# Four products instead of six for 16 gate columns, and a gate scan behind another evacuation

**Profile.** How to read it: one execution, slowest core, us unless ns; L and a number is a source line. 1 busy time by engine, 2 the same in 40 slices (tenths; PEclk the granted TensorE clock), 3 DMA queues, 4 the chain that set the end, 5 groups by cost and what they waited for, 6 DMA issues and landing times.

```text
span 1284.1 us, 24797 instructions
## 1 busy us (share of the span) xinstructions
PE 1229.3 (96%) x9677; PEld 1193.1 (93%) x9677; DVE 814.2 (63%) x1174; ACT 262.0 (20%) x514; POOL 700.0 (55%) x565
## 2 busy tenths in 40 slices
PE   6978999999999999999999998999999999999995
PEld 6966799999999999999999985799999999999995
DVE  6988477777777732116544688666877887872221
ACT  3015332111111110002111165422112112110002
POOL 6732257556656666665644432156665665566661
PEclk9989999999999999999999999899999999999998
DMA  6311123222223232233222310132222222323221
GB/s 211 116 58 34 36 67 99 82 92 87 82 84 95 82 99 87 94 98 110 83 84 65 102 60 23 34 109 89 93 82 86 93 82 82 95 84 96 88 79 71
DMA packets 35524, 108.91 MB, mean 85 GB/s; under 512 B 5984, under 2 KB 7792, under 8 KB 35472
## 3 DMA queue, kind: packets, MB, share of 16 engines
q1 hardware_dynamic: 29232, 102.51, 24.7%
q10 hardware_dynamic: 6240, 5.64, 1.5%
HBM read 103.00 MB, written 5.13 MB: 84 GB/s over the span
## 4 chain that ended last, share of the span: by engine, by line
PE 88%; DVE 8%; ACT 2%; issue 1%; DMA 0%; POOL 0%; ACTq 0%; POOLq 0%; SPq 0%; DVEq 0%
PE psum L423 28%; PE psum L425 27%; PE psum L424 27%; DVE even_winsum L1340 1%; PE psum L741 1%; PE psum L608 1%; DVE small L1561 1%; DVE even_rope_swapped L1322 1%; PE psum L756 1%; DVE even_diff L1343 0%; DVE gate_tmp L1490 0%; PE psum L582 0%; PE psum L556 0%; DVE diff_probs L1576 0%; DMA x<-in_x 0%
## 5 line engine op out<-in xcount | busy, mean ns | idle before, releaser
L423 PE MATMUL psum<-h_hi,w_hi 128*128 128x272 f32 x2032 | 593.5, 292 | 15.1 <-DVE h_lo L1177 10.8
L425 PE MATMUL psum<-h_hi,w_lo 128*128 128x272 f32 x2032 | 588.5, 290 | 0.0
L424 PE MATMUL psum<-h_lo,w_hi 128*128 128x272 f32 x2032 | 585.5, 288 | 0.0
L394 POOL TENSOR_TENSOR w_lo<-w_raw,w_hi 128x1024 fp32r<-128x1024 f32 x187 | 464.9, 2486 | 15.6
L423 PEld LDWEIGHTS psum<-h_hi,w_hi 128*128 128x128 f32 x2032 | 383.0, 188 | 20.3 <-issue 17.0
L424 PEld LDWEIGHTS psum<-h_lo,w_hi 128*128 128x128 f32 x2032 | 383.7, 189 | 0.2
L425 PEld LDWEIGHTS psum<-h_hi,w_lo 128*128 128x128 f32 x2032 | 382.9, 188 | 0.0
L391 POOL TENSOR_TENSOR tick<-tick 1x1 f32<-1x1 f32 x183 | 38.8, 212 | 530.0 <-PE psum L425 529.6
L423 PE MATMUL psum<-y_hi,w_hi 128*128 128x272 f32 x832 | 246.8, 297 | 3.6 <-DVE x L1193 2.8
L425 PE MATMUL psum<-y_hi,w_lo 128*128 128x272 f32 x832 | 242.9, 292 | 0.0
L424 PE MATMUL psum<-y_lo,w_hi 128*128 128x272 f32 x832 | 241.8, 291 | 0.0
(11 more groups left out here) (205 smaller groups left out, 1104.7 us busy)
## 6 DMA issues: line engine op xcount, KB each, us to landing
w_raw<-in_weights SPq DMA_DIRECT2D x187, 512.0 KB, 3.5
x<-in_x SPq DMA_DIRECT2D x8, 272.0 KB, 5.5
out_y<-x SPq DMA_DIRECT2D x8, 272.0 KB, 2.4
out_diff_v_new<-odd_dv ACTq DMA_DIRECT2D x1, 1024.0 KB, 6.2
out_diff_k_new<-odd_kT ACTq DMA_DIRECT2D x1, 1024.0 KB, 4.5
even_rope<-in_rope ACTq DMA_DIRECT2D x1, 544.0 KB, 3.5
odd_rope<-in_rope ACTq DMA_DIRECT2D x1, 544.0 KB, 4.0
consts<-in_consts ACTq DMA_DIRECT2D x1, 384.5 KB, 4.8
```

Of the source, the lines that this page charges most:

```text
L394: pool.tensor_tensor(w_lo[:, k], w_raw[:, k % RAW], w_hi[:, k].bitcast(F32), ALU.subtract).then_inc(w_ready, 1)
L423: pe.matmul(out, wh, xh[:, cols], start=first and n == 0, stop=False)
L424: pe.matmul(out, wh, xl[:, cols], start=False, stop=False)
L425: ins = pe.matmul(out, wl, xh[:, cols], start=False, stop=last and n == len(pairs) - 1)
```

**Starting point.**

- median of 3 runs: 1284.98 us (1284.3 to 1286.83)
- the profiled execution: its own time: 1286.24 us
- the profiled execution: its span: 1284.1 us
- PE busy: 1229.3 us (96%)
- DVE busy: 814.2 us (63%)
- POOL busy: 700.0 us (55%)
- ACT busy: 262.0 us (20%)
- PE's share of the chain that ended last: 88% (DVE 8%, ACT 2%)
- mean granted TensorE clock: 0.986

**Task.**

```python
z = h @ w_in                                   # h: rms_norm(x), w_in 1024 x 3088
cq, ck, cv, cg, cr, dq, dk, dvv = jnp.split(z, [...], axis=-1)      # cr: 16 columns
log_a = jax.nn.log_sigmoid((cr @ w_gate2 + b_gate).astype(f32)) / GATE_NORM   # w_gate2 16 x 256
# gla_chunked, in blocks of 64 tokens:
cum = jnp.cumsum(gb, axis=2)
q_dec = qb * jnp.exp(cum)
k_dec = kb * jnp.exp(-cum)
... kb * jnp.exp(last - cum) ...
```

**Modification.** The weights of the 16 gate columns are laid out twice in their slab, at columns 0 to 15 and 32 to 47 of each 128. After the split GpSimd writes the low part of the 16 columns over the second copy in `w_hi`. TensorE then multiplies 48 weight columns by `h_hi` and by `h_lo`, in two halves: four products for each of the eight pieces instead of six. The partitions 0 to 15 then hold the part of the high weights, 32 to 47 that of the low ones; the gate's weights, also laid out twice (48 rows with 16 zero rows between), add the two in the next product. GpSimd's loop is parted in two around the new copy. On VectorE the second half's scan, which stood behind the evacuation of slab 2 together with the first, now stands behind that of slab 3.

```diff
+            first_odd = S_ODD_IN // RING
+            with pool.Fori(1, first_odd + 1) as i:
+                for k in range(RING):
+                    split(i, k)
+
+            pool.wait_ge(w_ready, S_ODD_IN + 1)
+            cr = S_ODD_IN % RING
+            pool.tensor_scalar(w_hi[:, cr].rearrange("p (c m) -> p c m", c=KC)[:, :, 32:48],
+                               w_lo[:, cr].bitcast(F32).rearrange("p (c m) -> p c m", c=KC)[:, :, 0:16],
+                               1.0, 0.0, ALU.mult, ALU.add).then_inc(stacked, 1)
+            with pool.Fori(first_odd + 1, NSLAB // RING) as i:
...
+            def low_rank(acc, s, c):
+
+                wh = w_hi[:, s % RING, c * P:c * P + 48]
+                for half in range(2):
+                    cols = slice(half * HALF, (half + 1) * HALF)
+                    out = psum[0:48, 2 * acc + half, 0:HALF]
+                    pe.matmul(out, wh, h_hi[:, c, cols], start=c == 0, stop=False)
+                    ins = pe.matmul(out, wh, h_lo[:, c, cols], start=False, stop=c == KC - 1)
+                return ins
...
+                    if n_norm and n == 0:
+                        pe.wait_ge(stacked, 1)
                     for c in range(KC):
                         if n == 0:
                             pe.wait_ge(h_ready, KC * n_norm + c + 1)
-                        ins = tiles(in_acc(n_norm == 0, n), s0 + n, h_tiles(c, c + 1), c == 0, c == KC - 1)
+                        if n_norm and n == 0:
+                            ins = low_rank(in_acc(False, n), s0 + n, c)
+                        else:
+                            ins = tiles(in_acc(n_norm == 0, n), s0 + n, h_tiles(c, c + 1), c == 0, c == KC - 1)
...
-                            ins = pe.matmul(psum[:, 2 * j + half, 0:HALF], o_wg[0:16, j * P:(j + 1) * P],
-                                            o_cr[0:16, half * HALF:(half + 1) * HALF], start=True, stop=True)
+                            ins = pe.matmul(psum[:, 2 * j + half, 0:HALF], o_wg[0:48, j * P:(j + 1) * P],
+                                            o_cr[0:48, half * HALF:(half + 1) * HALF], start=True, stop=True)
...
-            dma(o_wg[0:16, :], io["gate_w"], in_odd)
+            dma(o_wg[0:48, :], io["gate_w"], in_odd)
...
-                    o(ve.tensor_tensor(halves(o_cr[0:16, :]), src[0:16], halves(rstd[0:16, :]), ALU.mult), evac)
+                    o(ve.tensor_tensor(halves(o_cr[0:48, :]), src[0:48], halves(rstd[0:48, :]), ALU.mult), evac)
...
-                if n == 2:
-                    for j in range(2):
+                if n in (2, 3):
+                    for j in (n - 2,):
 
                         gt = gate_tmp[j]
                         ve.wait_ge(gate_l, j + 1)
...
-    cr[:, 0:16] = oi[:, 1536:1552]
+    cr[:, 0:16] = cr[:, 32:48] = oi[:, 1536:1552]
...
-    out["gate_w"] = f["gla_w_gate2"][0]
+    out["gate_w"] = np.zeros((48, 256), np.float32)
+    out["gate_w"][0:16] = out["gate_w"][32:48] = f["gla_w_gate2"][0]
```

More of the change, by code:

```diff
@@ L246, in build @@
         ticks = sem("ticks")
-        w_hi_done, w_ready = sem("w_hi_done"), sem("w_ready")
+        w_hi_done, w_ready, stacked = sem("w_hi_done"), sem("w_ready"), sem("stacked")
         slab_done, mid_done = sem("slab_done"), sem("mid_done")
@@ L400, in _ @@
                 split(0, k, first=True)
-            with pool.Fori(1, NSLAB // RING) as i:
+            first_odd = S_ODD_IN // RING
[8 more added lines that the diff above has]
+            with pool.Fori(first_odd + 1, NSLAB // RING) as i:
                 for k in range(RING):
@@ L1654 @@
 _INS = {"x": (P, KC, T), "weights": (NSLAB, P, 1024), "consts": (P, NCONST), "pool_w": (P, 4, P),
-        "swa_v": (P, P), "rope": (P, 2, T), "swa_k": (P, P), "pool_past": (P, 4, PS), "gate_w": (16, 256),
+        "swa_v": (P, P), "rope": (P, 2, T), "swa_k": (P, P), "pool_past": (P, 4, PS), "gate_w": (48, 256),
         "lambda": (P, 256), "state": (P, 256), "diff_k": (P, 4, P), "diff_v": (P, 512)}
```

**Estimate beforehand.** The prediction took TensorE to set the pace in the first slabs of the odd layer's input projection and behind; 0.7 + 0.6 = 1.3 us gained gave 1283.6 us, with 8 chances in 10 for 1281.8 to 1285.5 us.

**After the run.** The kernel needs nearly the same time, 0.21% less.

| | before | after |
|---|---|---|
| median | 1285.37 us (22 runs, 1284.12 to 1287.67) | 1282.65 us (22 runs, 1281.45 to 1284.65) |
| ratio to before | | 0.9979, 95% interval 0.9972 to 0.9986 |
| the profiled execution: its own time | 1286.24 us | 1281.45 us |
| its span | 1284.1 us | 1279.6 us |
| mean granted TensorE clock | 0.986 | 0.988 |

The account below looks back on a forecast made before the run.

Parts of the forecast that it names:

- The 16 products bring only a part of their price, since VectorE's norm holds them up: Odd layer's low-rank slab: of 2.0 us for 16 products, 0.7 us gained, as TensorE then waits for VectorE.
- The moved scan takes away TensorE's break of 0.6 us: Odd projection, ahead of the sixth slab: fourth slab's evacuation comes about 5.5 us earlier, so TensorE's 0.6 us break goes.
- The copy on GpSimd costs nothing, the gate's evacuation makes no new wait, the next evacuations have room: Odd projection: copy some 5 us ahead of use; gate evacuation ends 590.42, second slab near 591.2; later evacuations over 1 us spare.
- The sum of 1.3 us: Odd layer's input projection: 0.7 us at the low-rank slab plus 0.6 us at TensorE's break, 0.1% of the run.
- 48 weight columns might run at the pace of plain f32: Low-rank slab: about 0.5 us per product, 32 take 16 us instead of 6, kernel about 1294 us; slower by over 0.2%: 0.09.
- Behind it TensorE remains the limit, so it should reach the end: After the odd projection's changed stretch: TensorE still sets the pace, so the 1.3 us gain should reach the kernel's end.

**Why the prediction was half the size.**

The prediction was 1283.6 us with a range of 1281.8 to 1285.5, and 0.74 for a change within 0.2%. The time was 1282.65, 0.21% below before: inside the range, but with a gain of 2.7 us where 1.3 were forecast, and just over the bound of 0.2%, for which there had been only 0.17. That the range held is owed to its width: about half of the gain comes from something that the sum has no term for.

- **The 16 products bring only a part of their price, since VectorE's norm holds them up.** Right, and a little mis-sized: 0.7 us were forecast; with this part alone the projection's stretch became 0.54 us shorter. TensorE waits 1.15 us for the last low part of the input.
- **The moved scan takes away TensorE's break of 0.6 us.** Right: with the scan alone the stretch became 0.67 us shorter and the wait was gone.
- **The copy on GpSimd costs nothing, the gate's evacuation makes no new wait, the next evacuations have room.** Right: the copy's 0.30 us ended nearly 5 us ahead of its use, and the wait for the last low part is TensorE's only one in the projection.
- **The sum of 1.3 us.** It holds for the stretch it was made for: 1.20 us in the two traces.
- **48 weight columns might run at the pace of plain f32.** They don't: their starts lie 0.12 to 0.13 us apart, as those of 128 columns do. "TensorE: Matmul & The Clock Gate" of the Trainium skill, in its section "Back-to-back issue gap", has a formula for the isolated gap between two products in which only the moving columns and the clock stand; for 272 columns it gives an estimate of 116 ns at full clock and 227 ns at half. The traces have about 125 and about 230: the half clock agrees, and at full clock the products start some 8% further apart.
- **"Behind it TensorE remains the limit, so it should reach the end."** This step failed. It took the rest of the kernel as a piece of fixed length that merely starts earlier, and it isn't. In the odd attention TensorE waits much (before, it was busy for 17.9 of the 24 us from 776 to 800), and there its granted clock falls to half in some places; where there is slack a fall is free, where products set the pace it is paid. In the trace of before the clock was at half through most of 821 to 829 us while TensorE had products to do, and the last units took 84.11 us; in that of after the only fall lay at 782 to 786, and they took 81.15. Six traces agree: with a granted clock of 1.00 from 818 to 832 us the last units took 81.15 us (two traces), with 0.88 they took 82.54 to 82.58 (three), with 0.76 they took 84.11 (one).

The main cause of the measured gain is thus 1.2 us of shorter projection, and about as much again from what the granted clock did late in the odd attention because that attention began earlier. The second part shows without the change: ten products taken out of another slab of the kernel before (1.25 us in its trace) made it 2.98 us faster, at least 1.4 us by the interval. Ten products put into the kernel after (1.26 us) brought it from 1282.65 back to 1284.9 us, though the spread of its 11 runs would also allow a shift of 1.26 us alone. With twelve further products ahead of every second piece of the output projection in the attention, which kept the clock full there, the kernels before and after differed by 1.45 us, in too few runs to exclude 2.7.

The clock differs over many executions too, and not only in the profiled ones. The mean granted clock averaged 0.9866 in 43 executions of the kernel before (those run beside the experiments), 0.9877 in 22 of the kernel after and 0.9877 in 10 of the kernel before with ten products less; with ten more in the kernel after it lay between, at 0.9870 in 11. As an estimate, 0.0011 of 1283 us is 1.4 us of TensorE's time, about the size of the second part; falls at the start and the end of the kernel are in it as well.

Another 0.3 us lie outside the span: an execution's time exceeds its span by 2.1 us in the kernel before and by 1.8 us in every kernel that has the low-rank products, with or without the moved scan. What makes it was not tried. With it the fixed gain is 1.5 us of the 2.7.

**What to carry to other kernels.**

A gain of a microsecond ahead of a stretch with a falling clock need not be passed on as it is: look for the stretches where the granted clock is under 1.00 and ask whether TensorE is waiting or working while it is low. To find out whether a gain that is too large or too small is the change's own, put the time back at a neutral place, or take the same time out of the kernel before; here ten products less in the kernel before gave 2.98 us for 1.25, clear of the noise, which the traces of the change alone could not show. And the price of removed products is paid out only up to the next operand that is not ready: here 0.54 of 2.0 us.

**What was not expected of the hardware.**

The shift of the attention moved medians of 10 to 22 runs by more than itself, and in the traces the place and the length of the late fall differed with it, though not one to one: ten products more brought the projection back to its length before, but only the shorter fall (0.88 against 0.76 from 818 to 832 us). The Trainium skill's page "TensorE: Matmul & The Clock Gate" (section "What's actually happening") calls the clock gate's watch "free-running" and says that "it doesn't reset when your kernel starts". If it stood in no relation at all to the kernel's start, an earlier attention should meet it on average as a later one does; the medians with ten products less (2.98 us for 1.25, the means 2.74) say otherwise, and those with ten more (2.25 us for 1.26) point the same way. Why the two are related was not found out.

And further work can make a fall go away: twelve products more in every second place of the attention kept the clock at 1.00 from 745 to 880 us, at a net price of about 8 us.
